# First table of the state-space branch by shifted products on TensorE, and block 0's x loads placed behind the merge weights

### What does this kernel compute?

```python
D_MODEL = 1024; BATCH = 8; SEQ = 2048; SSM_WIDTH = 512; SSM_GROUP = 16; SSM_STATE = 64
N_HEADS = 8; HEAD_DIM = 64; IDX_HEADS = 4; INDEX_TOPK = 256; D_FF = 2816
...
h = _rms(x, norm1_g[l])
proj = h @ w_in[l]
u, q, k, v, qi, ki, wi, gates = jnp.split(proj, IN_SPLITS, axis=-1)
y_ssm = _s5_branch(u, A_re[l], A_im[l], log_dt[l], B_re[l], B_im[l], C_re[l], C_im[l],
                   D_skip[l], w_glu[l], b_glu[l])
q = _rms(q.reshape(bsz, L, N_HEADS, HEAD_DIM), q_norm_g[l])
k = _rms(k, k_norm_g[l])
ki = _rms(ki, idx_k_norm_g[l])
y_att = _dsa_branch(q, k, v, qi, ki, wi)          # top 256 keys of each query by index score
g_ssm, g_att = jnp.split(gates, N_BRANCH, axis=-1)
merged = (jax.nn.sigmoid(g_ssm) * (y_ssm @ w_proj_ssm[l])
          + jax.nn.sigmoid(g_att) * (y_att @ w_proj_attn[l]))
x = x + merged @ w_out[l]
h2 = _rms(x, norm2_g[l])
x = x + (jax.nn.silu(h2 @ w_ffn_gate[l]) * (h2 @ w_ffn_up[l])) @ w_ffn_down[l]
```

### What does the change do?

`M00` is now built by TensorE. For each of eight groups of four, eight products with a slice of `ZZ` (zeros with a 16 x 16 identity in the middle) put `KR` 16 partitions further down and 16 columns further right into one bank of PSUM, and ScalarE copies the bank into `M00`. The clearing by GpSimd and its eight DMAs are gone, and what waited for those DMAs now waits for the eviction. In the planner the products are steps of TensorE's table line, with banks from the ring "U". Also in the planner, the x loads of block 0 come after the load of the last merge weights of block 0 (`("mg", 0, 7)`).

```diff
--- before.py
+++ after.py
@@ -294,9 +294,9 @@
     for n in range(8):
         add("PE", "pair", ("m1", n), 1.3 if n % 2 else 0.02, [("ch", 24 + 2 * (n // 2) + 1), ("us", 3, 3)], prio=2.3, ring="U", freer=("mf", n))
         add("ACT", "mf", ("mf", n), 0.62, [("m1", n // 2 * 2 + 1)], prio=2.2)
-    add("POOL", "z", ("z", 0), 4.0, [("us", 3, 3)], prio=1)
-    for i8 in range(8):
-        add("POOL", "m0", ("m0", i8), 0.8, [("kf", 7), ("z", 0)], prio=1)
+    for n in range(8):
+        add("PE", "pair", ("sm", n), 1.4, [("kf", 2 * (n // 2) + 1)], prio=2.3, ring="U", freer=("sf", n))
+        add("ACT", "sf", ("sf", n), 0.62, [("sm", n)], prio=2.2)
     for i in range(3):
         af = [("m1", 7), ("wt", 7), ("kk", 7), ("km", 3)] if i == 0 else []
         add("DVE", "cs", ("cc", i), [2.3, 1.3, 2.3][i], af, prio=1)
@@ -446,7 +446,7 @@
         if b:
             add("SP", "ys", ("ldys", b), 3.0, [("m0", b - 1, 7)], prio=1)
         for t in range(4):
-            add("SP", "x3" if b == 3 else "x", ("ldx", b, t), 3.0, [("dm", qt) for qt in X_LAST] if b == 3 else [("sty", b - 1, 1, t)] if b else [("spy", 3)], prio=2)
+            add("SP", "x3" if b == 3 else "x", ("ldx", b, t), 3.0, [("dm", qt) for qt in X_LAST] if b == 3 else [("sty", b - 1, 1, t)] if b else [("spy", 3), ("mg", 0, 7)], prio=2)
         for oc in range(8):
             w = ("mg", b, oc)
             add("PE", post, ("m1", b, oc), 8 * MM, [w, ("ldxn", b)] + ([("h", b - 1, 21)] if tail else []), prio=3, ring="PR", freer=("mt", b, oc, 0))
@@ -874,6 +875,8 @@
                     e.wait_ge(w_ev.sem, w_ev.at(prev[1]))
                 elif prev[0] == "kk":
                     e.wait_ge(k_ev.sem, k_ev.at(prev[1]))
+                elif prev[0] == "sm":
+                    e.wait_ge(m0_ev.sem, m0_ev.at(prev[1]))
                 else:
                     e.wait_ge(m1_ev.sem, m1_ev.at(prev[1]))
 
@@ -978,6 +981,14 @@
                                     i = e.matmul(ps[u_bank(("m1", n - 1 + g2))][:, tsl(q)], lhsT=B_[rows, pr, 8:16, :].rearrange("p k c -> p (k c)"),
                                                  rhs=C_[rows, pr, 1:9, :].rearrange("p k c -> p (k c)"), start=(part == 0), stop=(part == 1))
                         i.then_inc(m1_mm.sem, m1_mm.up(n))
+                elif kind == "sm":
+                    n = st[1]
+                    u_free(st)
+                    e.wait_ge(k_ev.sem, k_ev.at(2 * (n // 2) + 1))
+                    for i8 in range(8):
+                        i = e.matmul(ps[u_bank(st)].rearrange("p (g t) -> p g t", g=4)[:, :, 16 * i8:128], lhsT=ZZ[0:16, 0, 112 - 16 * i8:240 - 16 * i8],
+                                     rhs=KR[:, 4 * n:4 * n + 4, 0:128 - 16 * i8], start=(i8 == 0), stop=(i8 == 7), skip_group_check=True)
+                    i.then_inc(m0_mm.sem, m0_mm.up(n))
 
         def act(e):
             e.dma_start(out=AR, in_=A_re).then_inc(lam_in.sem, 16)
@@ -1035,6 +1046,12 @@
                     g0 = 8 * (n // 2)
                     e.activation(out=M01[:, g0:g0 + 8, :].rearrange("p (q g2) t -> p g2 q t", g2=2)[:, n % 2], in_=ps[u_bank(("m1", n))].rearrange("p (q t) -> p q t", q=4),
                                  func=AF.Copy).then_inc(m1_ev.sem, m1_ev.up(n))
+                elif kind == "sf":
+                    n = st[1]
+                    if n == 0:
+                        e.wait_ge(us_mm.sem, us_mm.at((3, 3)))
+                    e.wait_ge(m0_mm.sem, m0_mm.at(n))
+                    e.activation(out=M00[:, 4 * n:4 * n + 4, :], in_=ps[u_bank(("sm", n))].rearrange("p (g t) -> p g t", g=4), func=AF.Copy).then_inc(m0_ev.sem, m0_ev.up(n))
                 elif kind == "qs":
                     tt = st[1]
                     e.wait_ge(q_mm.sem, q_mm.at(tt))
@@ -1303,15 +1320,6 @@
                 if st[0] == "cf":
                     e.wait_ge(kn.sem, kn.at(max(0, 2 * st[1] - 2)))
                     conv(e, st[1])
-                elif st[0] == "z":
-                    e.wait_ge(us_mm.sem, us_mm.at((3, 3)))
-                    e.memset(M00, 0.0).then_inc(po.sem, po.up("m00"))
-                elif st[0] == "m0":
-                    i8 = st[1]
-                    if i8 == 0:
-                        e.wait_ge(k_ev.sem, k_ev.at(7))
-                        e.wait_ge(po.sem, po.at("m00"))
-                    e.dma_start(out=M00[16 * i8:16 * i8 + 16, :, 16 * i8:128], in_=KR[:, :, 0:128 - 16 * i8]).then_inc(m0_in.sem, 16)
 
         def sp(e):
             def load_x(tt):
```

More of the change, by code:

```diff
@@ L521, in take @@
         return v
-Seam = namedtuple("Seam", "kv_mm q_tr k_tr q_ev kt_ev cpy qn kn sq_ok red u2_ok w_ev m1_ev k_ev tables rho m0_in k_two q_out qi_out")
+Seam = namedtuple("Seam", "kv_mm q_tr k_tr q_ev kt_ev cpy qn kn sq_ok red u2_ok w_ev m1_ev k_ev tables rho m0_ev k_two q_out qi_out")
 class Sig:
@@ L807, in phase_front @@
         qi_out = [sig("f_qi_out%d" % b) for b in range(4)]
-        m0_in = sig("f_m0_in")
+        m0_mm = sig("f_m0_mm")
+        m0_ev = sig("f_m0_ev")
         k_two = sig("f_k_two")
@@ L1347, in sp @@
                             e.dma_start(out=UK[1][h][rows, csl(tt // 4)], in_=UK[0][h][rows, csl(tt // 4)]).then_inc(k_two.sem, 16)
-        return (pe, act, dve, pool, sp), Seam(kv_mm, q_tr, k_tr, q_ev, kt_ev, cpy, qn, kn, sq_ok, red, u2_ok, w_ev, m1_ev, k_ev, ac, po, m0_in, k_two, q_out, qi_out)
+        return (pe, act, dve, pool, sp), Seam(kv_mm, q_tr, k_tr, q_ev, kt_ev, cpy, qn, kn, sq_ok, red, u2_ok, w_ev, m1_ev, k_ev, ac, po, m0_ev, k_two, q_out, qi_out)
     def phase_main(front):
@@ L1476, in pe @@
             e.wait_ge(front.m1_ev.sem, front.m1_ev.at(7))
+            e.wait_ge(front.m0_ev.sem, front.m0_ev.at(7))
             e.wait_ge(front.k_ev.sem, front.k_ev.at(7))
@@ L1550, in pe @@
                     if n == 0:
-                        e.wait_ge(front.m0_in.sem, 128)
+                        e.wait_ge(front.m0_ev.sem, front.m0_ev.at(7))
                     e.wait_ge(s_ok.sem, s_ok.at(n // 2))
```

### Where does the old version spend its time?

One profiled execution on the slowest core, in us unless ns is written; L12 is line 12 of the kernel. 1 busy time (PEld: TensorE's weight loads), 2 busy tenths in 40 slices (PEclk: granted clock), 3 DMA queues, 4 the chain that ended last, 5 costly groups with the idle time before them and its releaser, 6 DMA issues.

```text
span 1355.3 us, 23713 instructions; the slowest of 8 cores (1334.0 to 1355.3 us)
## 1 busy us (share of the span) xinstructions
PE 1072.9 (79%) x6344; PEld 500.5 (37%) x6344; DVE 905.3 (67%) x1423; ACT 816.6 (60%) x1372; POOL 393.4 (29%) x1148
## 2 busy tenths in 40 slices
PE   0789843168675759999876899988879989997999
PEld 0346412013222224444332444433344435443444
DVE  5889834874767788888888688878869861122211
ACT  4655542447776678869776888776799745313110
POOL 0001102543466644435562322326412100110000
PEclk9989966556777869999997999998989989997999
DMA  6968565875556565344552233453623432552431
GB/s 157 240 132 128 80 99 93 129 113 135 93 168 136 148 142 168 116 139 148 176 186 82 67 140 109 142 196 122 226 99 128 149 138 89 202 181 76 150 115 55
DMA packets 52818, 182.55 MB, mean 135 GB/s; under 512 B 6496, under 2 KB 21776, under 8 KB 42112
## 3 DMA queue, kind: packets, MB, share of 16 engines
q1 hardware_dynamic: 38992, 149.18, 32.5%
q0 software_dynamic: 9040, 29.83, 16.4%
q10 hardware_dynamic: 4656, 2.03, 0.6%
HBM read 188.49 MB, written 42.99 MB: 171 GB/s over the span
## 4 chain that ended last, share of the span: by engine, by line
PE 52%; issue 13%; DVE 12%; POOL 8%; ACT 6%; DMA 6%; SPq 1%; POOLq 1%; ACTq 1%; DVEq 0%
PE psall L1629 19%; PE psall L1643 10%; PE psall L1598 7%; PE psall L1609 3%; DMA q_scratch<-arena 2%; PE psall L1508 2%; PE psall L1512 2%; DVE arena L1921 2%; PE psall L1526 2%; POOL arena L2098 2%; POOL arena L2099 2%; ACT arena L1688 1%; POOL arena L2066 1%; POOL arena L2100 1%; PE psall L898 1%
## 5 line engine op out<-in xcount | busy, mean ns | idle before, releaser
L1688 ACT ACTIVATE arena<-arena 128x1024 uint8<-128x1024 f32 (+6 forms) x224 | 303.9, 1357 | 127.8 <-POOL arena L2100 111.1
L1921 DVE TENSOR_SCALAR_CACHE_REDUCE arena<-arena 128x640 uint8<-128x640 f32 (+6 forms) x224 | 313.8, 1408 | 86.6 <-POOL arena L2100 78.5
L1629 PE MATMUL psall<-arena 128*128 128x512 bf16 x1408 | 326.1, 385 | 7.1 <-ACT arena L1776 5.2
L1598 PE MATMUL psall<-arena 128*128 128x512 bf16 x768 | 183.1, 395 | 21.8 <-DVE arena L1982 15.7
L1629 PEld LDWEIGHTS psall<-arena 128*128 128x128 bf16 x1408 | 136.5, 99 | 170.6 <-issue 19.9
L1643 PE MATMUL psall<-arena 128*128 128x512 bf16 x704 | 162.4, 382 | 3.5 <-DVE arena L2017 3.4
L2098 POOL TENSOR_SCALAR arena<-arena 128x2 int32<-128x2 f32 x210 | 62.7, 298 | 298.6 <-DVE arena L1921 180.8
L1598 PEld LDWEIGHTS psall<-arena 128*128 128x128 bf16 x768 | 74.7, 101 | 119.7 <-issue 43.6
L2017 DVE TENSOR_TENSOR arena<-arena,psall 128x512 bf16<-128x512 f32 x88 | 60.4, 687 | 76.5 <-PE psall L1629 60.5
L1701 ACT ACTIVATE arena<-psall 128x512 bf16<-128x512 f32 x136 | 80.9, 595 | 36.1 <-PE psall L1508 32.7
L1643 PEld LDWEIGHTS psall<-arena 128*128 128x128 bf16 x704 | 67.1, 98 | 82.2 <-issue 8.7
(11 more groups left out here) (248 smaller groups left out, 1606.0 us busy)
## 6 DMA issues: line engine op xcount, KB each, us to landing
arena<-wgu_scratch SPq DMA_DIRECT2D x44, 1024.0 KB, 5.4
arena<-wm_scratch SPq DMA_DIRECT2D x32, 768.0 KB, 6.3
arena<-x SPq DMA_DIRECT2D x32, 512.0 KB, 6.3
arena<-wd_scratch SPq DMA_DIRECT2D x16, 1024.0 KB, 5.7
arena<-wo_scratch SPq DMA_DIRECT2D x8, 1024.0 KB, 5.8
y<-arena SPq DMA_DIRECT2D x32, 256.0 KB, 2.2
arena<-wd_scratch SPq DMA_DIRECT2D x8, 768.0 KB, 4.9
wgu_scratch<-w_ffn_gate POOLq DMA_DIRECT2D x5, 1024.0 KB, 12.1
```

What stands on the lines that cost most here:

```text
L1598: i = e.matmul(bank(st), lhsT=w[:, o0 + 128 * kc:o0 + 128 * kc + 128], rhs=src[:, kc, :], start=(kc == 0), stop=(kc == n - 1))
L1629: i = e.matmul(bank(st), lhsT=w[:, kc, :], rhs=XB[:, kc, :], start=(kc == 0), stop=(kc == 7))
L1688: e.activation(out=jk[:, 0:width(qt)], in_=isc[qt], func=AF.Sign, bias=bias, accum_out=CNT[:, k, 1:2]).then_inc(ca.sem, ca.up((k, j)))
L1921: e.tensor_scalar(out=jk[:, 0:width(qt)], in0=isc[qt], scalar1=thr, scalar2=float(KSEL - width(PAIR[k][1])), op0=ALU.is_ge, op1=ALU.add, a ...
```

### What were the times without the change?

| | before |
|---|---|
| median of 3 runs | 1353.13 us (1352.78 to 1453.4) |
| the profiled execution's own time | 1356.85 us |
| span of its slowest core (core 4) | 1355.3 us |
| spans of the 8 cores | 1334.0 to 1355.3 us |
| mean granted clock of TensorE, by core | 0.891 to 0.904 |
| busy on core 4 | PE 79%, DVE 67%, ACT 60%, POOL 29% of the span |
| chain of waits that ended last | PE 52%, issue 13%, DVE 12%, POOL 8%, ACT 6%, DMA 6% |

### Faster or slower?

Slower: a run takes 0.94% more time than it did.

| | before | after |
|---|---|---|
| median time | 1354.56 us (4 runs) | 1365.97 us (4 runs, 1365.26 to 1369.52) |
| ratio of after to before | | 1.0094, 95% interval 1.0062 to 1.0126 |
| first to last instruction, by core | 1334.0 to 1355.3 us | 1344.2 to 1363.7 us |
| busy TensorE, slowest core | 1072.9 us | 1097.3 us |
| first index score, median of the 8 cores | 204.6 us (197.5 to 224.3) | 210.5 us (202.5 to 214.1) |

The account below looks back on a forecast made before the run. Transfers were taken to bound the front-stage stretch where TensorE idles from 174 to 180 us. Terms: 6 + 2 - 4 - 1 = 3 us saved from 1353.13 us, so 1350 us, range 1335 to 1361 us.

Parts of the forecast that it names:

- The x loads: Main stage, block 0: 1.76 us to issue, still ahead of the first residual sum; counted 0, a few us either way.
- The products: Front stage, TensorE: 64 products need 8.5 us, partly in time it would have waited; counted as 4 us lost.
- The eight evictions: Front stage, ScalarE: eight at 0.60 us, 4.8 us, fit beside the products; counted as 1 us lost.
- The copies: Front stage, software DMA queue: the eight table copies own about a third of the q stores' wait; 6 us saved.
- The clock: Front stage, TensorE: a shorter pause lets it return sooner from its lower level; 2 us saved.
- The wait that the sum began from: Front stage: ScalarE's next q eviction waits 17.72 us for a store, until 184.38 us.
- The way to the other side: Front stage: products delay projections by 8.5 us, conversions alone keep stores waiting, nothing won back; about 1361 us, no chance given.

### Why was the prediction wrong?

The main cause is in two halves, each measured by itself. The planner's new dependence of the x loads, put alone into the kernel before, cost 0.48% (interval 0.12 to 0.83%; 5.8 us in the mean of the eight cores), because it reordered the main stage. The table by products alone cost 0.39% (0.06 to 0.71%; 7.4 us in that mean), because TensorE's products lengthened the front stage, which ends at the first index score. Together that is 0.87% of the 0.94%, and 13.2 of the 15.1 us, by which the whole change was slower; the rest is within the scatter of these means or is not explained. The prediction had the x loads at nothing, and had the products pay less than the copies and the clock gave back.

**The x loads, counted as 0: they cost 5.8 us.** The prediction saw the loads themselves, 1.76 us of issue and no one who needs them early, and there it was right: with the four loads moved by hand on SyncE's queue and every other list kept, the kernel took 0.9989 of the time before. It allowed "a few us either way" for a shift of the order of the main stage, and took none of it into the sum. But the dependence stands in the planner, which makes the lists of all five engines from it. With the dependence alone, the feed-forward stage of block 0, from its first gate product to its first down product, went from 99.0 to 105.6 us in the median core, the output projection ahead of it from 36.2 to 32.8 us, and the merge ahead of that from 135.5 to 138.1 us: 5.9 us more over the three. A wait of TensorE for a ScalarE exponential grew in the feed-forward stage from at most 0.9 to 4.1 us; yet taking that wait away, by two feed-forward steps (16 products) moved into it, left the stage at 104.4 us and the kernel at 1.0065 of the time before. So the loss lies in the order as a whole, and the single move that costs most was not found. Behind block 0's first down product the whole change lost another 5.2 us in its profile, and the dependence alone, with the same lists, none; that part stays open.

**The products, 8.5 us of TensorE's time counted as 4 us: mis-sized.** With 56 of the 64 products left out of the kernel with the table alone, and evictions and order kept, the first index score came at 203.4 us in the median core, against 211.3 us with all of them: 7.9 us for seven eighths of them. That kernel ran at 0.993 of the time before. The price of a bank at full clock was right: 1.06 us forecast, 1.07 us in the profile after. Two things were wrong.

First, the prediction let part of the products run in the time in which TensorE waits for the q stores. They could not: TensorE first needs a bank of PSUM that ScalarE must empty, and ScalarE's list has that eviction behind the q eviction that is itself waiting. In the profile after, on the slowest core, ScalarE is released at 172.21 us, evicts q, starts the other eviction at 172.70 us, and the first product starts at 173.54 us. The Trainium skill states that ScalarE's queue is strict first in, first out (PSUM — Partial Sum Buffer, Engine vs sequencer instructions); these rows agree.

Second, the products then ran at the lower clock: the granted clock was 0.50 from 174 to 186 us, after a stretch of 6 us in which TensorE had been busy 1.32 us, and five banks took 9.93 us, 2.0 us each. The Trainium skill names 1.2 and 2.4 GHz as the array's two levels, with the lower one after idle time (TensorE: Matmul & The Clock Gate, Part 1); the durations agree, 2.0 against 1.07 us for a bank. In all the 64 products kept TensorE busy 11.0 to 13.9 us by core, not 8.5.

**The eight evictions, counted as 1 us: no cost seen.** The kernel that keeps them and drops the 56 products reached its first index score 1.2 us sooner than the kernel before (203.4 against 204.6 us).

**The copies, counted as 6 us: mis-sized by more than half.** With the copies left out of the kernel before, the mean of the cores fell by 2.4 us and the ratio was 0.9974, with an interval that reaches 1.001; the first index score came 0.8 us sooner, less than it differs between kernels with the same front stage (204.6 to 207.0 us). With the copies gone two cores still waited 22 us each for q stores. So the copies owned little of the wait; that the conversions own it is argued from that, as no run leaves them out.

**The clock, counted as 2 us back: not borne out.** A shorter wait was to bring TensorE back to its full clock sooner. But the granted clock still fell to 0.50 behind the wait that stayed (5.84 us on the slowest core after), and the products were what ran there. No run prices this term by itself.

**The wait that the sum began from belonged to one core.** The 17.72 us come from the profile of the slowest core, whose first index score came at 224.3 us; the median of the eight cores was 204.6 us, and one had 197.5 us. After the change the slowest front stage was shorter, 214.1 us, while the median was 5.9 us longer. The time is that of the slowest core, but which core it is and how long it waits for the stores changes from run to run; a cost that every core pays, as the products and the order, stays in every run. That the slowest front stage was shorter after the change was chance: with the table alone, which has the same front stage, two cores came at 222.7 and 224.7 us.

**The way to the other side** (the products in full, 8.5 us, nothing won back, 1361 us) had the direction of the front stage right. That the table alone measured 1361.58 us is in part luck: the kernel before took 1354.87 us beside it, so it cost 0.39%, about 5 us of the slowest core, while its products kept TensorE busy 9.8 to 14.2 us. The order of the main stage, which that way left out, came on top.

### What carries over to other kernels?

Where a planner makes the order of all engines, a changed dependence is a change of the whole kernel: compare the lists before and after, and test a move by hand first, since it may cost nothing while the plan around it costs half a per cent. Work put "into a wait" of an engine only runs there if nothing it needs stands behind the same wait on another engine, and work of TensorE right behind a wait may run at the lower clock, as five of the eight banks did on the slowest core here. A long wait read from the slowest core should be looked up on the other cores before it is counted as something to win.

### What did the runs show of the hardware?

- A product with 16 rows of weights is no cheaper by the column than one with 128 rows: at full clock a bank of eight such products, 2304 columns in all, took 1.07 us, as forecast by columns from products with 128 rows (eight of 512 columns in 1.89 us).
- A store of 128 KB on the hardware queue landed after 10.4 us in the median on one core while conversions filled 73.4% of the engines' time through the software queue, and after 6.9 us on a core where the software queue filled 61.2%; the two queues share the 16 DMA engines. The Trainium skill says that each engine takes turns between the queues for which it has work (DMA: Bandwidth & Descriptors, Queues, rings and completion order); these stores did get through while the conversions ran, but late.
- The stage from the first gate to the first down product repeats closely over all cores and all kernels with one order of TensorE's steps (98.7 to 100.2 us in the five with the order before, 105.4 to 106.4 us in the two with the new one), while the front stage of one kernel scatters by 27 us over its cores. In the kernel before, ScalarE of core 4, the last at its first index score, waited 32.6 us in all for q stores, that of core 6, the first, 5.7 us.
